# Rounding and subtracting an expert's first two matrices in two pieces per block in place of four

### What is the reference?

```python
    def body(acc, blk):
        tok, wt, e = blk
        xb = x_pad[tok]
        hb = jax.nn.silu(xb @ w1_e[e]) * (xb @ w3_e[e])
        yb = (hb @ w2_e[e]) * wt[:, None].astype(xb.dtype)
        return acc.at[tok].add(yb.astype(acc.dtype)), None
```

### What was edited?

ScalarE rounds W13 in two pieces of 2048 columns, each with four slices of the contraction, and VectorE subtracts the same two pieces. The counts in the semaphores `s_wh` and `s_wl` go from four to two per block; TensorE waits ahead of slices 0 and 4 in place of 0, 2, 4 and 6. In ScalarE's tail the second piece of block g+1 stands where the fourth stood, behind the rows; the output copy of g-1 comes next after the third matrix, ahead of the wait for the load, and the first piece of g+2 comes last. On VectorE one piece stands on either side of the gate and the rows.

```diff
             def next_up(e, b):
-                hold(sp, s_wl, 4 * blocks_to(e))
+                hold(sp, s_wl, 2 * blocks_to(e))
                 expert_up(e + 2, b)
...
                 for k in range(KT):
-                    if k % 2 == 0:
-                        hold(pe, s_wl, 4 * g + k // 2 + 1)
+                    if k % 4 == 0:
+                        hold(pe, s_wl, 2 * g + k // 4 + 1)
...
                 for c in cs:
-                    act.activation(W13h[:, b, :, 2 * c:2 * c + 2, :],
-                                   W13[:, ds(par, 1), :, 2 * c:2 * c + 2, :].rearrange("p o w k n -> p (o w) k n"), ACT.Copy)\
+                    act.activation(W13h[:, b, :, 4 * c:4 * c + 4, :],
+                                   W13[:, ds(par, 1), :, 4 * c:4 * c + 4, :].rearrange("p o w k n -> p (o w) k n"), ACT.Copy)\
                         .then_inc(s_wh, 1)
...
                 gate_block(g, b)
                 rows_exact(g + 1)
-                up_exact((here, None), 1 - b, [3])
+                up_exact((here, None), 1 - b, [1])
                 hidden_exact(g)
                 down_exact(down, g)
+                outputs(g - 1, 1 - b, 16 * g)
                 if more:
                     up_exact(up_, b, [0], g + 1)
 
-                outputs(g - 1, 1 - b, 16 * g)
-                if more:
-                    up_exact(up_, b, [1, 2])
-
...
                 for c in cs:
-                    hold(dve, s_wh, 4 * g + c + 1)
-                    k = slice(2 * c, 2 * c + 2)
+                    hold(dve, s_wh, 2 * g + c + 1)
+                    k = slice(4 * c, 4 * c + 4)
...
                     down_rest(down, g - 1)
-                    up_rest(up_, g + 1, j, range(2))
+                    up_rest(up_, g + 1, j, [0])
                     hidden_block(g, 1 - j)
                     rows_rest(g + 1, j)
-                    up_rest(up_, g + 1, j, range(2, 4))
+                    up_rest(up_, g + 1, j, [1])
```

More of the change, by code:

```diff
@@ L1470, in outputs @@
                 act.activation(yo[:, b, :], pair(2), ACT.Copy).then_inc(ro["ya"], 1)
-            up_exact(regs(0), 0, range(4))
+            up_exact(regs(0), 0, range(2))
             rows_exact(0)
             gate_block(0, 0)
-            up_exact(regs(1), 1, range(3))
+            up_exact(regs(1), 1, [0])
             def tail(g, b, more=True):
@@ L1483, in tail @@
                 rows_exact(g + 1)
-                up_exact((here, None), 1 - b, [3])
+                up_exact((here, None), 1 - b, [1])
                 hidden_exact(g)
                 down_exact(down, g)
+                outputs(g - 1, 1 - b, 16 * g)
                 if more:
                     up_exact(up_, b, [0], g + 1)
-                outputs(g - 1, 1 - b, 16 * g)
-                if more:
-                    up_exact(up_, b, [1, 2])
             rows_exact(1)
-            up_exact((expert_raw(act, 1), None), 1, [3])
+            up_exact((expert_raw(act, 1), None), 1, [1])
             hidden_exact(0)
             down_exact(regs(0), 0)
-            up_exact(regs(2), 0, range(3), 1)
+            up_exact(regs(2), 0, [0], 1)
             with act.Fori(0, np1) as i:
@@ L2008, in hidden_rest @@
                 rest(hTl[:, :], PS[:, 6, 0:P], hTh[:, :], s_hl)
-            up_rest(expert_raw(dve, 0), 0, 0, range(4))
+            up_rest(expert_raw(dve, 0), 0, 0, range(2))
             rows_rest(0, 0)
             hidden_block(0, 0)
-            up_rest(expert_raw(dve, 1), 1, 1, range(4))
+            up_rest(expert_raw(dve, 1), 1, 1, range(2))
             rows_rest(1, 1)
```

### What did one profiled run look like?

One profiled execution on the slowest core, in us unless ns is written; L12 is line 12 of the kernel. 1 busy time (PEld: TensorE's weight loads), 2 busy tenths in 40 slices (PEclk: granted clock), 3 DMA queues, 4 the chain that ended last, 5 costly groups with the idle time before them and its releaser, 6 DMA issues.

```text
span 2515.3 us, 41136 instructions
## 1 busy us (share of the span) xinstructions
PE 2335.1 (93%) x10680; PEld 1768.2 (70%) x10681; DVE 1441.4 (57%) x2227; ACT 1311.5 (52%) x2086; POOL 495.2 (20%) x484
## 2 busy tenths in 40 slices
PE   6899999999999989989898699899999999999993
PEld 6777888997777767864474376677777777776772
DVE  6567311115555551452546377687787886777775
ACT  5158311126666662101411376677777776776774
POOL 0000000000000000100000044444444444444442
PEclk8999999999999999999969899999999999999997
DMA  7111122210111114581231289978799899899996
GB/s 265 41 54 36 56 70 76 68 34 26 51 42 39 52 45 180 183 293 68 76 122 42 94 296 330 381 189 269 229 308 312 274 284 332 269 304 368 287 292 207
DMA packets 175275, 436.69 MB, mean 174 GB/s; under 512 B 11825, under 2 KB 100042, under 8 KB 157530
## 3 DMA queue, kind: packets, MB, share of 16 engines
q1 hardware_dynamic: 134842, 277.42, 29.8%
q0 software_dynamic: 40144, 158.12, 22.7%
q10 hardware_dynamic: 208, 0.07, 0.0%
HBM read 356.63 MB, written 79.46 MB: 173 GB/s over the span
## 4 chain that ended last, share of the span: by engine, by line
PE 70%; DMA 10%; issue 6%; DVE 5%; ACTq 4%; ACT 3%; DVEq 1%; SPq 0%; POOL 0%; POOLq 0%
PE PS L761 16%; PE PS L763 15%; PE PS L762 15%; DMA W<-in_w_e_dram 6%; PE PS L993 4%; PE PS L1137 3%; DMA moe_sum_dram<-yo,sidx 3%; PE PS L897 3%; PE PS L947 3%; PE PS L1044 2%; ACTq L523 2%; PE PS L1110 2%; PE PS L925 1%; ACTq L519 1%; PE PS L1051 1%
## 5 line engine op out<-in xcount | busy, mean ns | idle before, releaser
L1804 DVE TENSOR_TENSOR W13l<-W,W13h 128x1024 fp32r<-128x1024 f32 x408 | 487.3, 1220 | 63.6 <-ACT W13h L1441 62.5
L1441 ACT ACTIVATE W13h<-W 128x1024 fp32r x408 | 419.0, 1054 | 51.3 <-DMA W<-in_w_e_dram 44.6
L761 PE MATMUL PS<-W13h,xTh 128*128 128x512 f32 x808 | 330.5, 409 | 47.7 <-DVE xTl L1804 46.6
L761 PE MATMUL PS<-hH,Wh 128*128 128x512 f32 x768 | 317.0, 413 | 6.9 <-DVE Wl L1579 6.6
L763 PE MATMUL PS<-W13h,xTl 128*128 128x512 f32 x808 | 322.5, 399 | 0.0
L762 PE MATMUL PS<-W13l,xTh 128*128 128x512 f32 x808 | 320.8, 397 | 0.0
L763 PE MATMUL PS<-hH,Wl 128*128 128x512 f32 x768 | 301.3, 392 | 0.0
L762 PE MATMUL PS<-hL,Wh 128*128 128x512 f32 x768 | 301.0, 392 | 0.0
L761 PEld LDWEIGHTS PS<-W13h,xTh 128*128 128x128 f32 x808 | 155.9, 193 | 88.4 <-issue 59.0
L1579 DVE TENSOR_TENSOR Wl<-Wraw,Wh 128x1024 fp32r<-128x1024 f32 x64 | 78.1, 1223 | 242.0 <-ACT Wh L1181 241.7
L726 POOL DMA_INDIRECT moe_sum_dram<-yo,sidx x101 | 182.2, 1804 | 157.6 <-DMA moe_sum_dram<-yo,sidx 57.7
(11 more groups left out here) (328 smaller groups left out, 4133.2 us busy)
## 6 DMA issues: line engine op xcount, KB each, us to landing
W<-in_w_e_dram SPq DMA_DIRECT2D x192, 1024.0 KB, 9.2
Wraw<-in_w_in_dram SPq DMA_DIRECT2D x56, 512.0 KB, 3.7
AW<-in_w_ada_dram POOLq DMA_DIRECT2D x8, 2048.0 KB, 13.3
AW<-in_w_ada_dram SPq DMA_DIRECT2D x8, 1024.0 KB, 19.6
XS<-in_x_dram SPq DMA_DIRECT2D x4, 1024.0 KB, 8.4
Wraw<-in_w_proj_rnn_dram SPq DMA_DIRECT2D x8, 512.0 KB, 3.4
gated_dram<-gateT POOLq DMA_DIRECT2D x8, 512.0 KB, 3.4
heads_hi_dram<-oTh POOLq DMA_DIRECT2D x8, 512.0 KB, 2.9
```

The source lines that it names most:

```text
L761: pe.matmul(dst, lh, rh, start=first, stop=False)
L1441: act.activation(W13h[:, b, :, 2 * c:2 * c + 2, :], W13[:, ds(par, 1), :, 2 * c:2 * c + 2, :].rearrange("p o w k n -> p (o w) k n"), ACT.C ...
L1804: dve.tensor_tensor(out_, whole, exact.bitcast(fp32), ALU.subtract).then_inc(s, 1)
```

### How long did it take before?

| | |
|---|---|
| median of 3 runs | 2515.63 us (2510.42 to 2519.9) |
| the profiled execution, its own time | 2516.93 us |
| its span | 2515.3 us |
| TensorE matmul busy | 2335.1 us (93%) |
| VectorE busy | 1441.4 us (57%) |
| ScalarE busy | 1311.5 us (52%) |
| GpSimd busy | 495.2 us (20%) |
| granted TensorE clock, mean | 0.964 |

### What happened to the run time?

New time over old: 1.0032, so close to no change.

The changed kernel took 2522.53 us (median of 20 runs, 2516.77 to 2530.17), the kernel before 2514.59 us (median of 20, 2509.18 to 2523.92). The ratio is 1.0032, 95% interval 1.0020 to 1.0043: about 8 us slower. The profiled execution has a span of 2520.0 us. Ratios leave out one slow execution of 6005.69 us, in the experiment with the output copy early and the adds held to the gate.

A forecast was written before the change was run, and what follows sets the result against it. TensorE was taken as nearly always busy in the expert loop, stalling on late weight loads or scatter-adds. Losses of about 10 and 6 us against a gain of 12 gave net about +4 us: 2520 us, range 2499 to 2540.

The forecast's parts named there:

- one term of the sum: Expert loop, output copy ahead of the load's wait: adds start earlier, gaining 1 to 2.5 us perhaps 8 times, say 12.
- the cost of the later weight load: Expert loop: next load issued 0.6 to 1.1 us later, at most 22 times on the path, likelier 13 x 0.8, about 10 us.
- Removing two passes per engine: Expert loop, ScalarE and VectorE: two passes fewer per block each, same columns, engines a quarter idle; counted as nothing.
- The second half: W13 rounded after the rows: VectorE done at 1816.5, TensorE wants it at about 1816.7; no stall, little slack.
- rounding behind it: Where the output copy waits for an add: first half rounded behind it, VectorE's gate product some 0.8 us later, 8 times: 6 us.

### Why was the prediction right or wrong?

The forecast was 2520 us, a little slower, with a range of 2499 to 2540; measured were 2522.53 us against 2514.59, ratio 1.0032 (1.0020 to 1.0043). The time came out near it, but one term of the sum had the wrong sign, and that the total is so near is partly luck: the cost of the later weight load was put 4 us too high and the costs of the two parts of the change don't add up, which made up for the wrong sign and for costs that stood in no term.

**The main cause is that W13 now goes from ScalarE to VectorE in pieces of 2048 columns.** With the output copy put back behind the first piece and the two long pieces kept, the kernel took 2524.37 us, 1.0035 (1.0016 to 1.0054) of the kernel before, as much as the whole measured loss, and at a granted clock that was not lower (0.967 against 0.965). VectorE's wait for rounded pieces rose from 62.5 to 179.7 us, and TensorE's wait ahead of its up products (those with W13) from 46.6 to 58.2 us. Of the two engines it is ScalarE's pass that seems to cost: with the new order and passes of 1024 the ratio was 1.0052 (1.0038 to 1.0067), with ScalarE at 2048 and VectorE still at 1024 it was 1.0081 (1.0068 to 1.0094).

- Removing two passes per engine was said to gain nothing. Right: ScalarE was 28 us and VectorE 20 us less busy over the two groups, and the kernel got slower.
- The second half was said to be ready just in time for TensorE. Right in the block that was read: in the changed kernel VectorE ends it at 2374.84, TensorE wants it at about 2375.2.
- The next weight load was said to go out 0.6 to 1.1 us later, 13 times on the path, about 10 us. The delay was just under its lower end: 0.56 us in the median (2.16 to 2.72 us after TensorE's start). What it costs was put too high: TensorE's stalls in the blocks that waited for a load sum to 41.8 us in place of 35.8, so 6 us. Part of that may be other things, since these stalls also grew with passes of 1024, where the load was issued on time (45.8 us, with the output copy moved ahead as well).
- Where the output copy waits for an add, 6 us were put down for rounding behind it. No run isolates this.
- The step that failed is the gain of about 12 us for issuing the adds earlier: the output copy no longer stood behind the wait for the load and a rounding pass, so the scatter-adds were to start earlier and stalls behind a late add were to shrink. The copy moved ahead alone cost 13.5 us (2527.86 us, 1.0059). It did free GpSimd of its wait for the copy, 158.5 to 4.2 us, but in the changed kernel its wait for the add before took most of that (57.7 to 197.7 us): the kernel issues an add only when the one before has landed. And an add that goes out earlier is not free. With the early copy alone, but each add held back until ScalarE's gate (the SiLU of the up products) of the block after next, the ratio was 1.0022 in place of 1.0059; a part of that is TensorE's granted clock, which rose with the hold (0.9637 to 0.9662).
- What stood in no term: the register loads. ScalarE reads seven registers from the block table in each block. In the changed kernel 22 of these loads took over 0.6 us, up to 1.49, in place of 0.28, and none before; they began 2.1 to 3.7 us after an add started to be issued. Blocks with a slow load carry 10.6 us of TensorE's stalls, but the blocks with neither a slow load nor a wait for weights lost 9.1 us of theirs (14.5 to 5.4), so that all blocks that did not wait for weights together lost only 1.4 us. The start of the loop, 1.8 us longer up to the second gate, was missing too.

In the two profiled executions, TensorE's stalls grew by 6.0 us in the blocks that waited for a weight load and by 1.4 in all others, and the start took 1.8 us longer. That is about 9 us (a part of the start may be counted twice) of the 10.6 us by which TensorE's idle time grew; the measured loss is 8 us.

The effects don't add: the early copy alone costs 0.59%, the long pieces alone 0.35%, both 0.32%. VectorE's long passes hold GpSimd back, which moves the adds away from where the early copy puts them: the median add went out 1.3 us ahead of the gate without the long passes and 0.6 us with them. That this is how they gain is argued from two runs: holding the adds to the gate gives 0.38% in the changed kernel with VectorE at 1024 (1.0081 to 1.0043) and nothing (1.0028 for 1.0032) in the changed one.

Three things stay open. First, how much of the stalls behind weight loads comes from the later issue itself. Second, what the early copy costs besides its slow register loads: with the adds held to the end of the up products only 3 of ScalarE's loads and none of VectorE's behind the gate were slow, and the ratio was still 1.0036; but 62 of VectorE's loads at the head of a block were, against 45 before, and the granted clock was 0.962 against 0.965. Third, what lowers the clock in some of these kernels: it was 0.0018 to 0.0031 under that of the kernel before with the early copy alone, with the new places and passes of 1024, with ScalarE alone at 2048, and with this last hold, and no run separates it from the waits.

### What carries over to other kernels?

Fewer, longer instructions are no gain on engines that are not the bottleneck, and in a chain of two engines the second can start only when the first has finished a whole piece: before merging pieces, look for what is released by the last piece, here a weight load. An operation that has slack is not free to move earlier: look at what it will start (here a scatter-add), what that one waits for in its turn, and what runs in the microseconds behind it. Undo each part of a change by itself, and expect that the parts don't add up. Set the granted clock beside each time: a difference of 0.3% in time can come with one of 0.3% in clock.

### What did the runs show of the hardware that was not expected?

A sequencer's register load from SBUF took 0.28 us on ScalarE and 0.31 on VectorE. Some took 0.6 to 1.5 us, nearly all of them when they began 2 to 4 us behind the start of a scatter-add's issue on GpSimd: in the changed kernel 22 of ScalarE's 51 loads in that window were slow and none of its 638 others; in the kernel before 44 of VectorE's 116 in the window were, and 3 of its 181 others. With the output copy alone moved ahead, 29 of ScalarE's loads lay in the window and none was slow, so the window is not all. Holding the adds to the gate, about 3 us later in the median, took the slow loads from VectorE's one behind the gate (11 to 0) to ScalarE (0 to 37), and letting them go 0.7 us earlier than that left 3 there, while VectorE's two at the head of a block went from 21 to 38 and to 62; no run shows the mechanism. The Trainium skill, in "DMA: Bandwidth & Descriptors", section "Latency and other measured facts", gives about 600 ns as the floor of a `tensor_load`; here the median is 280 ns, and the measurement decides.

GpSimd's small instructions end with VectorE's passes. Timeline of the changed kernel, 1810 to 1820 us, VectorE and then GpSimd:

```profile
1811.03 2.29 DVE L1801 TENSOR_TENSOR W13l<-W,W13h 128x2048 fp32r<-128x2048 f32 x1 [0.56 <-ACT W13h L1441]
...
1815.76 2.29 DVE L1801 TENSOR_TENSOR W13l<-W,W13h 128x2048 fp32r<-128x2048 f32 x1 [0.82 <-ACT W13h L1441]
```

```profile
1810.73 2.63 POOL L716 COPY idxb<-tokT 128x1 int32 x1
...
1815.82 2.27 POOL L723 COPY sidx<-tokT 128x1 int32 x1
```

Copies of one column per partition take 2.63 and 2.27 us, and end at 1813.36 and 1818.09, where VectorE's passes end (1813.32 and 1818.05). The median gather instruction took 2.44 us with passes of 2048 and 1.14 before. The Trainium skill says so in "SBUF — State Buffer", section "Who interferes with whom": a VectorE instruction with two SBUF inputs contends with a GpSimd instruction that reads SBUF. By that rule, the trace agrees for the copies. What wasn't expected is the sign: the kernel with VectorE's passes at 1024 took 1.0081 and the one with passes of 2048, which hold GpSimd up longer, 1.0032.
